# Attention of a hybrid diffusion layer: where the spread of 1/sum stands, and the banks and pieces of the value products

### What is the reference?

```python
s = (einsum('bqhd,bkhd->bhqk', qn, k_nope)              # 128 features
     + einsum('bqhr,bkr->bhqk', qr, k_rope)) * ATTN_SCALE  # 64 rotary features
p = softmax(s, axis=-1)
attn = einsum('bhqk,bkhd->bqhd', p, v)
...
mixed = concatenate([silu(g_mla) * attn, silu(g_pool) * pool, silu(g_conv) * conv], axis=-1)
y = x + gate * (mixed @ w_out)
```

### What was edited?

The spread of a pair leaves the place between nope and rotary of an odd unit and stands after the unit's rotary products. It writes a bank of its own (7) and the value product another (6), so neither alternates any more, and the value product waits no longer for recT. The value product of a pair is made as two of 128 queries, each waiting for its own transpose alone. On VectorE the reciprocal stands ahead of the odd unit's pass; on ScalarE the copy of R stands after the exponential of the next even unit, not of the odd one. Seven small modulation products move to bank 6 and end one unit earlier.

```diff
@@ -451,13 +451,13 @@
             def ramp_piece(l, i):
 
                 if i == 0:
-                    _, free = banks.take(("ramp", l), bank=7)
+                    _, free = banks.take(("ramp", l), bank=6)
                     for s, v in at("pe", free, "scb"):
                         e.wait_ge(s, v)
                 for s, v in at("pe", ("wmod",) + ramp_pieces(l)[i]):
                     e.wait_ge(s, v)
                 for k in range(8):
-                    ins = e.matmul(psG[7][:, i:i + 1], mramp[i][:, k * 128:(k + 1) * 128], scb[:, k:k + 1],
+                    ins = e.matmul(psG[6][:, i:i + 1], mramp[i][:, k * 128:(k + 1) * 128], scb[:, k:k + 1],
                                    start=(k == 0), stop=(k == 7))
                 if i in (1, 4, 6):
                     ins.then_inc(sig("pe_mod", ("ramp", l, i)), 1)
@@ -642,23 +642,28 @@
 
             def spread(l, p):
 
-                b, free = banks.take(("O", l, p), bank=6 + p % 2)
+                b, free = banks.take(("R", l, p), bank=7)
                 for s, v in at("pe", free, ("rlo", l, p), "poolconst"):
                     e.wait_ge(s, v)
                 for t in range(2):
                     c = (2 * p + t) % 4
-                    out = psG[b][:, 256 + t * 128:256 + (t + 1) * 128]
+                    out = psG[b][:, t * 128:(t + 1) * 128]
                     e.matmul(out, rhi[:, c:c + 1].broadcast_to([128, 128]), ident[:, :], start=True, stop=False)
                     ins = e.matmul(out, rlo[:, c:c + 1].broadcast_to([128, 128]), ident[:, :], start=False, stop=True)
                 ins.then_inc(sig("pe_r", ("R", l, p)), 1)
 
             def values(l, p):
                 _, h, _ = unit(2 * p)
-                for kt in range(12):
-                    for s, v in at("pe", ("v out", l, kt), ("PT", l, 2 * p), ("PT", l, 2 * p + 1), ("recT", l, p)):
-                        e.wait_ge(s, v)
-                    ins = e.matmul(psG[6 + p % 2][:, 0:256], vtok[:, kt * 512 + h * 128:kt * 512 + (h + 1) * 128],
-                                   probT[p % 3][:, kt, :], start=(kt == 0), stop=(kt == 11))
+                b, free = banks.take(("O", l, p), bank=6)
+                for s, v in at("pe", free):
+                    e.wait_ge(s, v)
+                for t in range(2):
+                    cols = slice(t * 128, (t + 1) * 128)
+                    for kt in range(12):
+                        for s, v in at("pe", ("v out", l, kt), ("PT", l, 2 * p + t)):
+                            e.wait_ge(s, v)
+                        ins = e.matmul(psG[b][:, cols], vtok[:, kt * 512 + h * 128:kt * 512 + (h + 1) * 128],
+                                       probT[p % 3][:, kt, cols], start=(kt == 0), stop=(kt == 11))
                 ins.then_inc(sig("pe_o", ("Ofull", l, p)), 1)
 
             def wout(l, half, oc, n):
@@ -706,13 +711,13 @@
             def attention(l):
                 def between(s):
 
-                    for i in {2: (0, 1), 3: (2, 3), 4: (4, 5), 5: (6,)}.get(s, ()):
+                    for i in {2: (0, 1), 3: (2, 3), 4: (4, 5, 6)}.get(s, ()):
                         ramp_piece(l, i)
+
+                for s in range(NU):
+                    scores(l, s, functools.partial(between, s))
                     if s >= 5 and s % 2 == 1:
                         spread(l, (s - 5) // 2)
-
-                for s in range(NU):
-                    scores(l, s, functools.partial(between, s))
                     if s >= 6 and s % 2 == 0:
                         values(l, (s - 6) // 2)
 
@@ -887,16 +892,16 @@
 
                 for s, v in at("act", ("R", l, p), ("gateR", l, p - 2) if p > 1 else ("qr out", l, 3, 1)):
                     e.wait_ge(s, v)
-                e.activation(out=recT[p % 2], in_=psG[6 + p % 2][:, 256:512],
-                             func=AF.Copy).then_inc(sig("a_r", ("recT", l, p)), 1)
+                e.activation(out=recT[p % 2], in_=psG[7][:, 0:256],
+                             func=AF.Copy).then_inc(sig("a_r", ("recT", l, p), ("free", ("R", l, p))), 1)
 
             def attention(l):
 
                 e.activation(out=warm[:], in_=epsT[:], func=AF.Exp).then_inc(sig("a_warm", "warm"), 1)
                 for u in range(NU):
                     exps(l, u)
-                    if u >= 3 and u % 2 == 1 and u < NU - 1:
-                        reciprocals(l, (u - 3) // 2)
+                    if u >= 4 and u % 2 == 0:
+                        reciprocals(l, (u - 4) // 2)
                 reciprocals(l, 14)
                 for c in range(2):
                     square(l + 1, c, 0)
@@ -1235,7 +1240,7 @@
                 made = [("mix", l, h, half)] if p % 2 else []
                 for s, v in at("dve", ("Ofull", l, p), ("gateR", l, p)):
                     e.wait_ge(s, v)
-                e.tensor_tensor(out=mixT[:, h, cols], in0=psG[6 + p % 2][:, 0:256], in1=gateR[p % 2],
+                e.tensor_tensor(out=mixT[:, h, cols], in0=psG[6][:, 0:256], in1=gateR[p % 2],
                                 op=ALU.mult).then_inc(sig("d_fin", ("free", ("O", l, p)), *made), 1)
 
             def residual(l, half, oc):
@@ -1271,17 +1276,17 @@
                 j = ramp_pieces(l)[0][1]
                 for s, v in at("dve", ("ramp", l, 6)):
                     e.wait_ge(s, v)
-                e.tensor_tensor(out=modT[:, 1, j:j + 7], in0=psG[7][:, 0:7], in1=small["b_modT"][:, 1, j:j + 7],
+                e.tensor_tensor(out=modT[:, 1, j:j + 7], in0=psG[6][:, 0:7], in1=small["b_modT"][:, 1, j:j + 7],
                                 op=ALU.add).then_inc(
                     sig("d_mod", ("free", ("ramp", l)), *[("modT",) + piece for piece in ramp_pieces(l)]), 1)
 
             def attention(l):
                 for u in range(NU):
-                    scores_out(l, u)
-                    if u == 5:
-                        ramp_pieces_out(l)
                     if u > 2 and u % 2 == 1:
                         reciprocal(l, (u - 3) // 2)
+                    scores_out(l, u)
+                    if u == 4:
+                        ramp_pieces_out(l)
                     if u >= 6 and u % 2 == 0:
                         finish(l, (u - 6) // 2)
                 reciprocal(l, 15)
```

### What does the profiler show before the change?

The page is one execution under the profiler, slowest core; times in us unless marked ns, Lnnn a source line. Parts: engine busy times, 40 slices in busy tenths (PEclk is TensorE's granted clock), DMA queues, the critical chain, the costliest instruction groups (busy, mean ns, idle before and its releaser), DMA issues.

```text
span 466.3 us, 9279 instructions; the slowest of 8 cores (461.5 to 466.3 us)
## 1 busy us (share of the span) xinstructions
PE 422.9 (91%) x2996; PEld 222.7 (48%) x2996; DVE 316.9 (68%) x515; ACT 248.2 (53%) x385; POOL 98.5 (21%) x195
## 2 busy tenths in 40 slices
PE   0539999899999899999999899999999999999992
PEld 0214464645454355555554344744443455555582
DVE  1327607767766989997337626748866999995477
ACT  0810019542326888887327768131228988885352
POOL 0640001412534022223302000000504122221000
PEclk9978999999999999999999999999999999999998
DMA  7999999999699899999877984173493999999037
GB/s 192 221 163 168 174 184 164 164 168 187 118 147 166 128 200 204 190 174 188 134 134 129 148 147 77 33 192 57 79 162 56 148 209 189 182 203 159 1 115 248
DMA packets 120495, 71.07 MB, mean 152 GB/s; under 512 B 104576, under 2 KB 108672, under 8 KB 118784
## 3 DMA queue, kind: packets, MB, share of 16 engines
q0 software_dynamic: 11760, 32.38, 43.6%
q1 hardware_dynamic: 108256, 38.05, 41.7%
q10 hardware_dynamic: 432, 0.04, 0.1%
HBM read 69.54 MB, written 6.82 MB: 164 GB/s over the span
## 4 chain that ended last, share of the span: by engine, by line
PE 58%; DMA 12%; ACT 12%; issue 6%; SPq 6%; DVE 5%; POOL 0%; ACTq 0%; DVEq 0%; POOLq 0%
PE psS L489 18%; PE psS L673 8%; ACT work L883 7%; SPq L1597 5%; DMA work<-work 5%; PE psO L489 5%; PE psO L660 4%; DMA work<-w_mod 4%; PE psS L567 3%; DMA xT_s<-xT 2%; PE psS L430 2%; PE psS L533 2%; PE psS L613 2%; PE psS L345 2%; DVE xT_s L1266 1%
## 5 line engine op out<-in xcount | busy, mean ns | idle before, releaser
L1220 DVE CUSTOM_DVE_ANT_1 work<-psS,maskb_s 128x1536 f32<-128x1536 f32 x64 | 111.8, 1750 | 13.7 <-PE psS L627 7.2
L489 PE MATMUL psS<-hT,ring 128*128 128x512 bf16 x440 | 102.5, 379 | 3.1 <-DVE work L1191 1.9
L883 ACT ACTIVATE work<-work,lowest 128x1536 bf16<-128x1536 f32 x52 | 81.7, 1572 | 13.3 <-DVE lowest L1220 13.0
L489 PEld LDWEIGHTS psS<-hT,ring 128*128 128x128 bf16 x440 | 42.0, 98 | 52.9 <-issue 5.0
L613 PE MATMUL psS<-knT,qnT 128*128 128x512 bf16 x192 | 51.9, 381 | 0.0
L660 PE MATMUL psO<-work,hT 128*128 128x256 bf16 x384 | 47.1, 272 | 3.3 <-DMA work<-work 3.0
L660 PEld LDWEIGHTS psO<-work,hT 128*128 128x128 bf16 x384 | 36.9, 98 | 16.7 <-issue 8.1
L673 PE MATMUL psS<-mixT,ring 128*128 128x512 bf16 x176 | 39.8, 379 | 0.0
L627 PE MATMUL psS<-krall,qrT 64*128 64x512 bf16 x192 | 34.0, 380 | 3.8 <-DVE lowest L1220 2.7
L840 ACT ACTIVATE mixT<-psS,bias 128x512 bf16<-128x512 f32 x13 | 8.4, 691 | 51.7 <-DVE bias L981 43.5
L1466 POOL TENSOR_TENSOR work<-work,mixT 128x256 f32<-128x256 f32 x32 | 21.5, 671 | 56.3 <-ACT work L890 54.7
(11 more groups left out here) (196 smaller groups left out, 667.9 us busy)
## 6 DMA issues: line engine op xcount, KB each, us to landing
ring<-w_in POOLq DMA_DIRECT2D x9, 1024.0 KB, 11.6
work<-w_mod POOLq DMA_DIRECT2D x27, 256.0 KB, 9.9
xT_s<-xT SPq DMA_DIRECT2D x8, 512.0 KB, 11.5
ring<-w_out POOLq DMA_DIRECT2D x4, 1024.0 KB, 11.2
mslot<-w_mod POOLq DMA_DIRECT2D x13, 256.0 KB, 12.3
ring<-w_in POOLq DMA_DIRECT2D x4, 512.0 KB, 11.5
ckvT_out<-work SPq DMA_DIRECT2D x4, 512.0 KB, 6.4
yT<-xT_s SPq DMA_DIRECT2D x4, 512.0 KB, 3.1
```

The lines of the kernel that those rows point to most:

```text
L489: ins = e.matmul(psG[b], slot[:, k * w + off:k * w + off + 128], hT[:, k, hsl(half)], start=(k == 0), stop=(k == 7))
L883: e.activation(out=prob[u % 5], in_=ssb[u % 2], func=AF.Exp, scale=-1.0, bias=lowest[:, u % 4:u % 4 + 1], accum_out=sums[:, u % 4:u % 4 + ...
L1220: e.tensor_tensor_reduce(out=ssb[u % 2].rearrange("p (a b) -> p a b", a=6), in0=psS[u % 2][:, :].rearrange("p (a b) -> p a b", a=6), in1=m ...
```

### What were the times without the change?

| | before |
|---|---|
| time, median of 3 | 468.15 us |
| the profiled execution, its own time | 467.9 us |
| its span on the slowest core (core 5) | 466.3 us |
| PE, DVE, ACT busy over the span | 91%, 68%, 53% |
| 180 to 200 us (attention of layer 0): PE, DVE, ACT busy | 19.61, 19.31, 17.58 us of 20 |
| 380 to 400 us (attention of layer 1): PE, DVE, ACT busy | 19.53, 19.05, 17.58 us of 20 |
| granted TensorE clock in both stretches | 1.00 |
| starts of three successive VectorE passes over odd units | 384.76, 388.60, 392.79 us |
| starts of successive ScalarE exponentials | 384.45, 386.68, 388.52, 390.51, 392.47 us |

### Did it help?

Change in run time: +0.41%.

The changed kernel took 469.28 us (median of 22 runs) against 467.82 us for the kernel before in runs beside it (22 runs); the ratio of the times is 1.0041, 95% interval 1.0026 to 1.0056. It is 0.3 to 0.6% slower, where 0.7% faster was forecast. Single runs in which one die showed a clearly lower TensorE clock are in neither side of the ratio. The profiled execution is a single one: it took 467.23 us, less than the median, and its span on the slowest core (3) is 465.7 us.

A forecast was written before the change was run, and what follows sets the result against it. The prediction took VectorE to set the pace in both attentions: 7.2 us of waits less 3.2 us on TensorE, 4 us gained, perhaps half a microsecond more at the layers' ends, giving 464.3 us, range 461.0 to 468.8.

The forecast's parts named there:

- The spread ahead of the odd rotary products costs VectorE 0.32 us, and with it the 7.2 us of waits come back: Both attentions: taking the spread's 0.32 us from ahead of odd units' rotary products should close most of VectorE's 7.2 us waits.
- Splitting the rotary products costs 0.2 us a pair, of which TensorE's slack takes half: TensorE, rotary products in two groups of three: 0.2 us more per pair, counted as 0.1 for 32 pairs, 3.2 us.
- Narrow value products cost TensorE nothing: TensorE's value products: 24 of 128 columns take 1.2 to 1.35 us, about what 12 wide ones take.
- Starting on the first transpose takes the long waits away: Value products: about half of 1.47 us done before the second transpose lands, closing most of 7.2 us, waits up to 1.0.
- The queue of transposes can hold the gain to 1 or 2 us: Transpose queue as second limit: median 1.816 us each, 3.6 of a pair's 4 us, can hold gain to 1 or 2.
- TensorE as the bound gives 470.5 us: Rival: TensorE pays 0.3 us for each of 32 pairs, 9.6 us against 7.2 gained, 470.5 us; slower given 0.11.

### Why the forecast of 4 us gained missed

The forecast took VectorE to be the pace of the attention and its 7.2 us of waits for late rotary products to be time that comes back, less 3.2 us on TensorE. The kernel became 0.4% slower (1.0026 to 1.0056) instead.

**The main cause.** No gain could come, because two limits lay just behind VectorE's, and the change lightens neither and lengthens both. "Period" below is the time of a pair of units (256 queries of one head).

The first limit is the transposes through the DMA engines. In the kernel after, the 31 gaps between a layer's 32 issues are 4.3 us in all, 0.14 us each: after the first, the queue waits for no exponential, so work that comes earlier to it cannot shorten the attention. The 32 take 66.4 us, 2.08 us a unit, 4.15 a pair. Two ways of making TensorE's list short again, the spread put back ahead of the rotary products and the spread moved on behind the next unit's nope products (the late spread), brought 469.11 and 469.48 us for 469.28. With the transposes halved (half of the keys left out), the second took 463.19 us.

The second limit is TensorE's own list, which the change lengthened from 3.73 to 4.14 us per pair: three rotary products in a piece of their own take 0.53 us where six together take 0.79. With the transposes halved but the change's order kept, every core ran at a median of 4.14 us and the kernel took 466.93 us, 3.7 us more than with the late spread. Each limit by itself forbids the gain.

**Where the slowdown on top comes from.** The two attentions, from the first score pass to the last value product, took 155.2 us before and 156.9 after (means of the cores, one execution each): 1.7 of the 1.9 us (0.41% of 467.8). With one wide value product per pair and all else as changed they took 155.9 us, and the kernel 1.0017 times the time before (0.9997 to 1.0037), against 1.0041 with two narrow ones (1.0026 to 1.0056). The intervals overlap, so this is a strong hint and no proof that the narrow products are the larger part.

The traces add a mechanism. The 384 extra products bring 770 instructions into the two attentions, and TensorE fetches 16 KB of instructions 5.88 times for 4.25 during a layer's transposes. Around each fetch the transposes nearly stop: about 20 of their packets take 1.4 us each on average where the usual one takes 18 ns. 3 us after a fetch has begun 0.8 us of their average flow are missing, and after 7 us 0.2 still are. So 1.63 fetches more cost, by an estimate from these two figures, 0.3 to 1.3 us of a layer's queue; the queue lost 0.6 and 1.6 us in the two layers. With 24 waits for a long-passed semaphore value added ahead of each value product of the kernel before, which has wide products, the same happened to the packets (188 long ones for 151, with 5.81 fetches); what it does to the time stayed hidden there, since those waits cost TensorE time of their own.

The Trainium skill, "Runtime: NRT & Kernel Launch", section "Instruction fetch mechanics", says that instructions are fetched in 16 KiB blocks of 256 and that the cost of a crossing is mostly hidden. The trace agrees on the blocks (29 for 26 of them with 770 instructions more, 257 each) and on TensorE, which was busy 20.00 of 20 us with a fetch in the middle; for the transposes in the same DMA engines the measurement decides, and there it is not hidden.

**Step by step.**

- *The spread ahead of the odd rotary products costs VectorE 0.32 us, and with it the 7.2 us of waits come back.* This step failed. The waits were 3.9 and 3.3 us before and are 3.5 and 3.0 after, 0.7 us less: gaps of up to 1.0 us in some pairs were exchanged for about 0.2 us in more pairs, since now TensorE's list is the longer one. Nor were 7.2 us there to be had: where VectorE did set the pace alone, with halved transposes and the late spread, the two attentions were 4.0 us shorter than before from first pass to last.
- *Splitting the rotary products costs 0.2 us a pair, of which TensorE's slack takes half.* The term was mis-sized. The split costs 0.28 us, the products behind nope come 0.09 later, narrow products and spread add 0.04: 0.41. VectorE alone needs 3.89 us a pair, measured with halved transposes and the late spread; TensorE's 3.73 fits under it, 4.14 does not.
- *Narrow value products cost TensorE nothing.* Nearly right for its time: 1.34 us for 24, 1.31 for 12. That they bring instruction fetches, which hold up the transposes, was left out.
- *Starting on the first transpose takes the long waits away.* Right: TensorE's waits for transposes on the slowest core fell from 3.4 us (1.6 and 1.8 in the two attentions) to 0.4, and the longest period from 4.6 to 5.4 us to mostly under 4.8. This fits with a median period 0.1 to 0.2 us longer costing only 0.3 and 0.9 us per layer.
- *The queue of transposes can hold the gain to 1 or 2 us.* Named, but read from the median of its issues, 1.8 us. With the gaps and the long ones the mean is 2.08 us a unit after, 4.15 a pair, against the 3.9 to 4.0 of the median period before: it left nothing at all.
- *TensorE as the bound gives 470.5 us.* This rival had half of the mechanism. That it came within 1.2 us of the time measured is luck: it set 9.6 us lost against 7.2 gained, and of the gain only 0.7 came.

What stays open is how the 1.9 us are shared between TensorE's list and the fetches. Wide products together with the late spread would tell; that kernel was not run.

### What carries over to other kernels?

Before pricing a wait of one engine as gain, work out for each engine and for the DMA queue the shortest period of a round from a stretch in which it does not wait; the gain ends at the second longest. For a queue take the time from first to last over all its transfers, not the median of one, and look at whether its gaps are as short as the shortest: then it is full. Splitting a product in two doubles its instructions; where the DMA engines are full at that moment, count the instruction fetches.

### What did the runs show of the hardware?

- A 16 KB instruction fetch of TensorE in the middle of transposes goes with a stop of nearly all their packets: about 20 of them, all in flight at once, take 1.4 us each on average where the usual one takes 18 ns, and in the third half microsecond 20 packets start where 364 do on average.
- Three products of 64 rows and 512 columns with another product behind them take 0.53 us; six in a row take 0.79 us, not 1.06. The first two of three start together (386.181 and 386.185 us), the third 0.22 us later and alone; of six, three pairs start 0.22 us apart.
- A wait on a value long passed is not free on TensorE: 24 in a row held it up for as much as 1.56 us and 48 for 3.04 us, 65 and 63 ns each. Part of that hides behind products still running: 384 of them in layer 0 lengthened its transposes, first to last, from 65.9 to 75.9 us, 26 ns each. With 768 it was 105.5 us, but there TensorE's granted clock also fell (0.86 over 154 to 260 us of the slowest core, where it was 1.00 in the attentions of the kernel before).
- The time that a transpose stays on its queue is elastic: 1.8 us in the median with the queue full, 1.45 us with the queue often idle, for the same transfer.
